# A small chain of row arithmetic moves from VectorE to GpSimd in a mixture-of-experts encoder

**Profile.** How to read it: one execution, slowest core, us unless ns; L and a number is a source line. 1 busy time by engine, 2 the same in 40 slices (tenths; PEclk the granted TensorE clock), 3 DMA queues, 4 the chain that set the end, 5 groups by cost and what they waited for, 6 DMA issues and landing times.

```text
span 1406.2 us, 19165 instructions
## 1 busy us (share of the span) xinstructions
PE 1355.3 (96%) x6754; PEld 1142.0 (81%) x6754; DVE 1162.7 (83%) x1256; ACT 1013.4 (72%) x1190; POOL 48.5 (3%) x41
## 2 busy tenths in 40 slices
PE   7999999998799999999999999999999999989997
PEld 6878999987678878888887888888788788868876
DVE  6886555556689989999998998999899899979984
ACT  6757444446577887878888887888878888768874
POOL 3000000000120000000000000000000000000000
PEclk9999999999799999999999999999999999999999
DMA  9406843377189799989989999998998999999920
GB/s 353 150 1 232 322 180 120 120 273 261 43 300 376 295 396 394 397 319 396 394 322 396 394 359 356 395 394 316 395 394 330 393 394 396 395 333 383 364 89 30
DMA packets 177761, 427.24 MB, mean 304 GB/s; under 512 B 3888, under 2 KB 12720, under 8 KB 177584
## 3 DMA queue, kind: packets, MB, share of 16 engines
q1 hardware_dynamic: 173248, 412.10, 78.4%
q0 software_dynamic: 3024, 11.01, 2.0%
q10 hardware_dynamic: 1440, 3.48, 0.7%
HBM read 420.28 MB, written 6.29 MB: 303 GB/s over the span
## 4 chain that ended last, share of the span: by engine, by line
PE 91%; DVE 3%; ACT 3%; issue 1%; DMA 1%; SPq 0%; ACTq 0%; DVEq 0%
PE G L1268 18%; PE G L1270 17%; PE G L1269 17%; PE Y L1268 11%; PE Y L1270 11%; PE Y L1269 11%; PE G L1582 2%; PE G L1386 2%; DVE lo_ring L739 1%; ACT hi_ring L440 1%; PE Y L1398 1%; PE G L1419 1%; DVE xT_lo L769 1%; DMA ring<-in_w_in 0%; PE G L1504 0%
## 5 line engine op out<-in xcount | busy, mean ns | idle before, releaser
L739 DVE TENSOR_TENSOR lo_ring<-ring,hi_ring 128x1024 fp32r<-128x1024 f32 x692 | 838.5, 1226 | 160.3 <-ACT hi_ring L440 117.8
L440 ACT ACTIVATE hi_ring<-ring 128x1024 fp32r<-128x1024 f32 x692 | 731.2, 1061 | 258.0 <-PE G L1270 150.9
L1268 PE MATMUL G<-hi_ring,xT_hi 128*128 128x512 f32 x896 | 356.0, 397 | 10.4 <-DVE lo_ring L739 5.7
L1270 PE MATMUL G<-lo_ring,xT_hi 128*128 128x512 f32 x896 | 351.3, 392 | 0.0
L1269 PE MATMUL G<-hi_ring,xT_lo 128*128 128x512 f32 x896 | 350.6, 391 | 0.0
L1268 PE MATMUL Y<-hi_ring,mT_hi 128*128 128x512 f32 x568 | 223.9, 394 | 0.0
L1270 PE MATMUL Y<-lo_ring,mT_hi 128*128 128x512 f32 x568 | 221.4, 390 | 0.0
L1269 PE MATMUL Y<-hi_ring,mT_lo 128*128 128x512 f32 x568 | 221.1, 389 | 0.0
L1268 PEld LDWEIGHTS G<-hi_ring,xT_hi 128*128 128x128 f32 x896 | 169.4, 189 | 47.4 <-DVE lo_ring L739 8.6
L1270 PEld LDWEIGHTS G<-lo_ring,xT_hi 128*128 128x128 f32 x896 | 169.1, 189 | 36.3
L1269 PEld LDWEIGHTS G<-hi_ring,xT_lo 128*128 128x128 f32 x896 | 169.3, 189 | 33.8
(11 more groups left out here) (233 smaller groups left out, 970.2 us busy)
## 6 DMA issues: line engine op xcount, KB each, us to landing
ring<-in_moe_wg SPq DMA_DIRECT2D x56, 2048.0 KB, 10.5
ring<-in_moe_wu SPq DMA_DIRECT2D x56, 2048.0 KB, 11.3
ring<-in_moe_wd SPq DMA_DIRECT2D x56, 2048.0 KB, 11.5
ring<-in_ffn_wg SPq DMA_DIRECT2D x5, 2048.0 KB, 9.3
ring<-in_ffn_wu SPq DMA_DIRECT2D x5, 2048.0 KB, 9.8
ring<-in_ffn_wd SPq DMA_DIRECT2D x5, 2048.0 KB, 9.0
ring<-in_ple_gate_w SPq DMA_DIRECT2D x4, 2048.0 KB, 7.6
ring<-in_w_out SPq DMA_DIRECT2D x2, 2048.0 KB, 12.1
```

The lines of the kernel that those rows point to most:

```text
L440: act.activation(hi_ring[:, n % AHEAD, :], where, ACT.Copy).then_inc(hi_done, 1)
L739: dve.tensor_tensor(lo_ring[:, n % AHEAD, :], where, hi_ring[:, n % AHEAD, :].bitcast(F32), ALU.subtract).then_inc(lo_done, 1)
L1268: pe.matmul(dst, s_hi, m_hi, start=start, stop=False, skip_group_check=True)
L1270: return pe.matmul(dst, s_hi, m_lo, start=False, stop=stop, skip_group_check=True)
```

**Starting point.**

| what | value |
|---|---|
| time, median of three | 1406.41 us |
| span of the profiled execution | 1406.2 us |
| TensorE busy | 1355.3 us (96%) |
| VectorE busy | 1162.7 us (83%) |
| ScalarE busy | 1013.4 us (72%) |
| GpSimd busy | 48.5 us (3%) |
| chain that ended last | TensorE 91%, VectorE 3%, ScalarE 3% |

**Computes.**

```python
def moe_swiglu(h, router_w, wg, wu, wd):
    logits = jnp.einsum('bsd,de->bse', h, router_w).astype(jnp.float32)
    top_v, top_i = lax.top_k(logits, TOP_K)          # 2 of 8
    top_p = jax.nn.softmax(top_v, axis=-1)
    gates = jnp.einsum('bske,bsk->bse', jax.nn.one_hot(top_i, N_EXPERTS, dtype=jnp.float32), top_p).astype(h.dtype)
    out = jnp.zeros_like(h)
    for e in range(N_EXPERTS):
        out = out + gates[..., e:e + 1] * swiglu(h, wg[e], wu[e], wd[e])   # 1024 -> 3584 -> 1024
    return out
```

**Change tried.** The nine VectorE operations that compute `row_of` are taken out. GpSimd does the same arithmetic in sixteen operations, after it has scaled the token rows, issued their stores and cleared `y_sb`, and before it waits for those stores. A new semaphore and a new scratch tensor serve it; fused operations become two, and each sum over eight experts becomes three halving additions.

```diff
+    slot_tab_late = sb("slot_tab_late", [P, T * NE])
+    row_step = sem("row_step")
 ...
 (VectorE, behind the low parts of the gathered tokens)
-        link(dve.tensor_scalar(late, rank1, P - NOWHERE, None, ALU.is_ge))
-        dve.scalar_tensor_tensor(out=rank1[:, :, MAIN:], in0=rank1[:, :, MAIN:], scalar=row_base[:, MAIN:], in1=late[:, :, MAIN:],
-                                 op0=ALU.add, op1=ALU.mult)
-        link(dve.tensor_tensor(rank1[:, :, 0:MAIN], rank1[:, :, 0:MAIN],
-                               row_base[:, 0:MAIN].unsqueeze(1).broadcast_to([P, T, MAIN]), ALU.add))
-        link(dve.scalar_tensor_tensor(out=rank1, in0=late, scalar=float((MAIN - 1) * P), in1=rank1, op0=ALU.mult, op1=ALU.add))
-        dve.tensor_tensor(hot1, hot1, rank1, ALU.mult)
-        link(dve.tensor_tensor(hot2, hot2, rank1, ALU.mult))
-        dve.tensor_reduce(row[:, :, 0:1], hot1, AX.X, ALU.add)
-        link(dve.tensor_reduce(row[:, :, 1:2], hot2, AX.X, ALU.add))
-        dve.tensor_copy(row_of[:, :, :], row).then_inc(rows_made, 1)
 ...
 (GpSimd, behind the scaling of the token rows)
         pool.memset(y_sb, 0.0).then_inc(y_out, 1)
+        def then(ins):
+            steps[0] += 1
+            ins.then_inc(row_step, 1)
+            pool.wait_ge(row_step, steps[0])
+
+        then(pool.tensor_scalar(late, rank1, P - NOWHERE, None, ALU.is_ge))
+        pool.tensor_scalar(shift, late, float((MAIN - 1) * P), None, ALU.mult)
+        then(pool.tensor_tensor(rank1, rank1, row_base.unsqueeze(1).broadcast_to([P, T, NE]), ALU.add))
+        then(pool.tensor_tensor(rank1[:, :, MAIN:], rank1[:, :, MAIN:], late[:, :, MAIN:], ALU.mult))
+        then(pool.tensor_tensor(rank1, rank1, shift, ALU.add))
+        pool.tensor_tensor(hot1, hot1, rank1, ALU.mult)
+        then(pool.tensor_tensor(hot2, hot2, rank1, ALU.mult))
+        for n in (4, 2, 1):
+            for hot in (hot1, hot2):
+                ins = pool.tensor_tensor(hot[:, :, 0:n], hot[:, :, 0:n], hot[:, :, n:2 * n], ALU.add)
+            then(ins)
+        pool.tensor_copy(row[:, :, 0:1], hot1[:, :, 0:1])
+        then(pool.tensor_copy(row[:, :, 1:2], hot2[:, :, 0:1]))
+        pool.tensor_copy(row_of[:, :, :], row).then_inc(rows_made, 1)
         pool.wait_ge(x_rows_in, 16 * T)
```

More of the change, by code:

```diff
@@ L1065, in _ @@
                 ins.then_inc(xlo_done, 1)
-        late = rt[:, 104:120].rearrange("p (t e) -> p t e", t=T)
-        row = rt[:, 137:141].rearrange("p (t c) -> p t c", t=T)
-        link(dve.tensor_scalar(late, rank1, P - NOWHERE, None, ALU.is_ge))
-        dve.scalar_tensor_tensor(out=rank1[:, :, MAIN:], in0=rank1[:, :, MAIN:], scalar=row_base[:, MAIN:], in1=late[:, :, MAIN:],
-                                 op0=ALU.add, op1=ALU.mult)
-        link(dve.tensor_tensor(rank1[:, :, 0:MAIN], rank1[:, :, 0:MAIN],
-                               row_base[:, 0:MAIN].unsqueeze(1).broadcast_to([P, T, MAIN]), ALU.add))
-        link(dve.scalar_tensor_tensor(out=rank1, in0=late, scalar=float((MAIN - 1) * P), in1=rank1, op0=ALU.mult, op1=ALU.add))
-        dve.tensor_tensor(hot1, hot1, rank1, ALU.mult)
-        link(dve.tensor_tensor(hot2, hot2, rank1, ALU.mult))
-        dve.tensor_reduce(row[:, :, 0:1], hot1, AX.X, ALU.add)
-        link(dve.tensor_reduce(row[:, :, 1:2], hot2, AX.X, ALU.add))
-        dve.tensor_copy(row_of[:, :, :], row).then_inc(rows_made, 1)
         def gathered_lo(half, value):
@@ L1216, in _ @@
         pool.memset(y_sb, 0.0).then_inc(y_out, 1)
+        hot1 = rt[:, 56:72].rearrange("p (t e) -> p t e", t=T)
+        hot2 = rt[:, 72:88].rearrange("p (t e) -> p t e", t=T)
+        late = rt[:, 104:120].rearrange("p (t e) -> p t e", t=T)
+        rank1 = rt[:, 120:136].rearrange("p (t e) -> p t e", t=T)
+        row = rt[:, 137:141].rearrange("p (t c) -> p t c", t=T)
+        shift = slot_tab_late.rearrange("p (t e) -> p t e", t=T)
+        steps = [0]
+        def then(ins):
[16 more added lines that the diff above has]
+        pool.tensor_copy(row_of[:, :, :], row).then_inc(rows_made, 1)
         pool.wait_ge(x_rows_in, 16 * T)
```

**Outcome.** Run time stayed within half a per cent, down by 0.22%.

The changed kernel takes 1402.72 us (median of 11 runs, 1400.78 to 1405.17) against 1405.71 us for the kernel before in the same series (11 runs, 1404.29 to 1407.33): ratio 0.9978, 95% interval 0.997 to 0.9985, so about 3.0 us faster.

What follows compares the result with a forecast made beforehand. TensorE was taken to set the pace, 91% of the chain that ended last. From 1406.41 us, 3.06 for the pause and about 0.6 for the rest were subtracted: 1402.8 us, range 1401.2 to 1405.4.

Steps and rivals of the forecast that it cites:

- the long operations were waiting for GpSimd: Ahead of the expert loop's first subtraction, two VectorE operations of 1.58 and 2.31 us were held until a GpSimd operation ended.
- the first subtraction would end before TensorE had used up its pieces: At the expert loop's head, the subtraction would end near 393.2 us, before TensorE ran out of pieces at 393.7.
- all 3.06 us of the pause would be gained: At the expert loop's head, TensorE's whole standstill until the first subtraction's end would vanish: 3.06 us gained.
- four pieces of lead would absorb most of what GpSimd still holds: In the expert loop, TensorE's lead would mostly cover GpSimd's second row product (2.4 us) and its small steps meeting subtractions.
- small steps on GpSimd might hold subtractions: In the expert loop, sixteen steps each hold a subtraction for half its 1.2 us, 9.6 us: about 1412 us; slower 0.06.
- part of the clock's loss, 1.7 us at most, would come back: Right after TensorE's pause, the granted clock of 0.79 and 0.87 costs at most 1.7 us; part should return.
- a net gain of about 0.6 us for all the rest: Beyond the pause, part of the clock's loss returning, against GpSimd's remaining work meeting the subtractions: about 0.6 us gained.

**Why the prediction was right in its time, and wrong in two of its terms.**

The forecast was 1402.8 us, a gain of 3.6 us; 1402.72 us was measured, 3.0 us under the 1405.71 us of the same series. That the two times agree within 0.1 us is partly luck: the gain was 0.6 us smaller than forecast, and the kernel before ran 0.7 us faster in this series than the 1406.41 us that the forecast started from. The main cause is as forecast: nine small VectorE operations stood ahead of the expert loop's first subtraction. They took 5.0 us because two of them met GpSimd's two row products, and TensorE stood still for 3.06 us. After the change the pause was 1.69 us, and the granted clock no longer fell behind it. A kernel with the nine operations on both engines took 1406.15 us against 1406.22 us for the kernel before, with the 3.1 us pause back. With them on neither engine at that place (on VectorE, but in the last expert's stage) it took 1402.7 us.

These lines of the trace before bear on the points below: GpSimd's two row products (POOL) one by one, and the matmuls (PE) with which the lower clock began and ended:

```profile
389.63 2.40 POOL L1211 TENSOR_TENSOR tok<-tok,misc 128x1024 f32<-128x1024 f32 x1
...
392.00 2.39 POOL L1211 TENSOR_TENSOR tok<-tok,misc 128x1024 f32<-128x1024 f32 x1
...
397.83 0.59 PE L1269 MATMUL G<-hi_ring,xT_lo 128*128 128x512 f32 x1
...
401.21 0.43 PE L1268 MATMUL G<-hi_ring,xT_hi 128*128 128x512 f32 x1
```

- **That the long operations were waiting for GpSimd: right.** In the trace before, the operation of 16 columns ended at 392.06 us and GpSimd's first row product at 392.03; the operation of 2 columns ended at 394.41 us and the second row product at 394.39. With GpSimd's products started later and nothing moved to another engine, the two operations of 1.58 and 2.31 us took 0.17 and 0.22 us, the nine took 1.5 us, and the kernel took 1401.92 us. The Trainium skill, page "SBUF — State Buffer", section "Who interferes with whom", says that a VectorE instruction with two inputs in SBUF contends with a GpSimd instruction that reads SBUF, and that the lock is exclusive; the traces agree, with 2.31 us for the operation of 2 columns, which has two such inputs. The operation of 16 columns, held for 1.58 us, has one. The subtraction, two SBUF inputs as well, took 3.41 us beside a product and 1.21 us beside GpSimd's clearing of `y_sb`, which reads nothing.
- **That the first subtraction would end before TensorE had used up its pieces: right.** After the change it ended at 389.87 us (388.39 + 1.48) and the fifth piece followed without a pause.
- **That all 3.06 us of the pause would be gained: wrong, too large.** The second row product took its turn behind the first subtraction, so the second subtraction took 3.41 us and TensorE waited 1.69 us one piece later. The pause gave back 3.06 - 1.69 = 1.37 us.
- **That four pieces of lead would absorb most of what GpSimd still holds: wrong for the row products.** Started in the changed kernel only when TensorE had finished eight pieces of the loop, they still made TensorE wait, 0.32 + 1.24 us, and that kernel took 1403.34 us. So about 1.6 us is what they cost in either place tried. Whether another place is free of it was not tried.
- **That small steps on GpSimd might hold subtractions: it is the other way round.** The first five steps took about 1.1 us each beside subtractions that kept 1.21 us. With all sixteen taken out (the nine operations on VectorE in the last expert's stage), the stretch from the first gathering matmul to the second transposes stayed at 41.49 us.
- **That part of the clock's loss, 1.7 us at most, would come back: right, but too small in the sum.** All of it came back. Behind the 3.06 us pause, eight matmuls started over 3.38 us (397.83 to 401.21 us) where they take about 1.82 us at the full clock, 8 x 0.227: a loss of 1.56 us. Both traces with a pause of 3.1 us show this dip (granted clock over 5 us 0.79, and 0.66 with the nine operations on both engines). None of the four with waits of 1.2 to 1.7 us shows it behind them.

The sum as measured: from the first gathering matmul to the second transposes, 44.76 us before and 41.49 us after, 3.27 us gained. Of that 1.37 us is the shorter pause and 1.56 us the clock; 0.25 us is the second half of the gathering matmuls, 3.18 us before and 2.93 us after, and about 0.1 us is not attributed. The 0.25 us goes with the granted clock, which was 0.50 when the gathering began and rose to 1.00 at 387.6 us before, 6.1 us behind the first gathering matmul, and at 383.8 us after, 5.6 us behind it; half a microsecond more at half the clock is worth about 0.25 us, as an estimate. In the other four traces it rose 3.9 to 6.0 us behind (3.9 in the changed kernel with the row products late, 6.0 with the nine operations on both engines), and nothing ahead of it was changed, so it is not counted as the change's. From the first matmul of the loop to the second transposes, 38.26 us before and 35.23 us after, the gain is 3.03 us. The forecast had 3.06 us for the pause and a net gain of about 0.6 us for all the rest, where the traces have 1.37 us and 1.6 to 1.9 us: it put too much on the pause and too little on the clock, and by luck the two errors nearly cancelled.

**What to carry to other kernels.**

When a VectorE operation of a few columns takes microseconds, look at what GpSimd does in the same microseconds, and check that their ends coincide, before counting operations: here shifting GpSimd's work in time gained as much as moving the operations away. A wait that is taken off the head of a loop may come back one piece later from the same source, so follow the next one or two buffers too. Price a pause of TensorE by the matmuls behind it as well as by its length: here the slower matmuls cost 1.56 us on top of a pause of 3.06 us.

**What the runs showed of the hardware that was not expected.**

- VectorE and GpSimd took turns rather than one of them keeping the way: after the change the first product ended, then the first subtraction (1.48 us), then the second product (3.37 us; the same product took 2.39 us before, so about 1 us of it was waiting, an estimate), then the second subtraction (3.41 us). With the products started later the turns were the same, and both products and both subtractions were long: 3.17, 3.21, 3.38 and 2.82 us.
- The first five GpSimd steps, of 2 or 16 columns, took 1.05 to 1.12 us in the changed kernel beside back-to-back subtractions, and the two that came when VectorE was between subtractions 0.22 and 0.23 us. I read a long step as waiting for one subtraction; it did not lengthen that subtraction, which kept its 1.21 us.
- The lower clock began about 1 us behind the end of the pause (396.80 to 397.83 us in the trace before), lasted about 3.4 us, and then full speed returned by itself while TensorE went on working.
